# Read-out by direction, early merge products, reordered routing and a last sum on TensorE, in a hybrid backbone layer

## The edit

The read-out's groups hold one direction each, the backward direction (already on chip) first; squares have two buffers, and a tile is finished once both its directions are scaled. The merge's 16 gate products for its first channel tile run near the end of the read-out, into two banks that outlive it, and the merge's second set of weights is loaded there. The merge's last row sum moves into its last products, and the first three products of the output projection end the merge. The routing signals its first constant earlier, makes the token list by a product of its own, and the first gather starts on that list alone. Half of the first expert tile's scaling goes to VectorE. In the last sum, tiles 2 and 3 are added by TensorE (identity products accumulated in PSUM) in place of VectorE.

```diff
 read_out
-        GROUPS = [[(1, 2 * i), (0, 2 * i), (1, 2 * i + 1), (0, 2 * i + 1)] for i in range(KT // 2)]
+        GROUPS = [[(d, 4 * i + q) for q in range(4)] for d in (1, 0) for i in range(KT // 4)]
+        sqs = [later[:, 0:4 * SEQ].rearrange("p (q n) -> p q n", q=4), merged[:, 4:8, :]]
+        means = [sums[:, k * SEQ:k * SEQ + SEQ] for k in range(2)]
 sync
-                box(0)
                 sp.dma_start(y0[:, :, :, :].rearrange("p c k t -> p c (k t)"),
...
+                box(0)
+                box(1)
...
                 next_loads(sp)
+                sp.wait_ge(root_s, 8)
+                last_loads(sp)
 tensor
+                def ahead(a, b):
+                    if a == 0:
+                        pe.wait_ge(w_loaded, 16)
+                        pe.wait_ge(cen_s, 16)
+                    for n in range(a, b):
+                        pe.matmul(means[n // KT], w_first[:, n, :], g["hT"][:, n % KT, CTX:TOK], start=(n % KT == 0), stop=(n % KT == KT - 1))
+                for q in range(4):
+                    mean(0, q)
+                mean(1, 0)
+                mean(1, 1)
+                variances(0)
+                mean(1, 2)
+                mean(1, 3)
+                mean(2, 0)
+                mean(2, 1)
                 pool_step(0)
...
+                pool_step(6)
+                ahead(0, 2)
+                gates_of(2)
+                ahead(2, 4)
+                gates_of(3)
+                spread_roots(3, 0)
+                pool_step(7)
+                ahead(4, 5)
+                gates_of(4)
+                ahead(5, 7)
+                gates_of(5)
+                spread_roots(3, 1)
+                ahead(7, 9)
+                gates_of(6)
+                ahead(9, 11)
+                gates_of(7)
+                ahead(11, 2 * KT)
 vector
+                for i in range(3):
+                    centre(i)
+                for i in range(2):
+                    for half in range(2):
+                        scale(i, half)
+                centre(3)
+                for i in (2, 3):
+                    for half in range(2):
+                        scale(i, half)
+                        dve.drain()
+                        for v in range(2):
+                            finish(4 * (i - 2) + 2 * half + v)
 merge, tensor
+                        if src is None and m == 0:
+                            continue
                         for k in range(n):
+                            if m == KT - 1 and name == "rp" and k == HK:
+                                rest(m, ps[0][2])
...
-                rest(KT - 1, ps[0][0])
+                pe.wait_ge(w_out_loaded, 16)
+                for k in range(AHEAD):
+                    pe.matmul(sums[:, 0:512], merged[:, k, 0:P], w_out[:, k, 0:512], start=(k == 0), stop=False)
 project_out, tensor
-                    for k in range(KT):
+                    for k in range(AHEAD if t + h == 0 else 0, KT):
 route, gpsimd
                 line(rev[:, :], [[-1, 8]], 8)
+                pool.drain().then_inc(cst, 1)
...
-                pool.wait_ge(tok_s, 1)
                 for p in range(2):
+                    pool.wait_ge(tok_s, p + 1)
 route, tensor
+                    if q % NT == 0:
+                        pe.wait_ge(hot, q // NT + 1)
+                    last = pe.matmul(pt_tok[:, :], row_hot[:, q, :], entries[:, 0, q, :], start=(q == 0), stop=(q == 2 * NT - 1))
+                last.then_inc(listed, 1)
+                pe.wait_ge(hot, 3)
+                for q in range(2 * NT):
+                    last = pe.matmul(pt[:, :, :], row_hot[:, q, :], entries[:, 1:3, q, :], start=(q == 0), stop=(q == 2 * NT - 1))
 route, vector
+                of_tiles(0, tokid[:, 0, :])
                 dve.drain()
-                tt(row_hot, at[:, :].unsqueeze(2).to_broadcast([P, 2 * NT, P]), row_n[:, :].unsqueeze(1).to_broadcast([P, 2 * NT, P]), ALU.is_equal)
+                for j in range(2):
+                    half = slice(j * NT, (j + 1) * NT)
+                    tt(row_hot[:, half, :], at[:, half].unsqueeze(2).to_broadcast([P, NT, P]), row_n[:, :].unsqueeze(1).to_broadcast([P, NT, P]), ALU.is_equal)
+                    dve.drain().then_inc(hot, 1)
+                of_tiles(1, tokid[:, 1, :])
+                of_tiles(2, R["gate"][:, :, :].rearrange("p j t -> p (j t)"))
 experts, scalar and vector
-                    copy_xT(act, p % 2).then_inc(s["xT"], 1)
+                    copy_xT(act, p % 2, KT if p else KT // 2).then_inc(s["xT"], 1)
+                for k in range(KT // 2, KT):
+                    last = dve.tensor_scalar(xT[:, 0, k, :], p_x[:, k, :], fcols[:, 0, k:k + 1], fcols[:, 1, k:k + 1], ALU.mult, ALU.add)
 experts, tensor: the last sum
+                for t in range(VT, NT):
+                    pe.wait_ge(gath[t], 32)
+                    for h in range(2):
+                        for j in range(2):
+                            last = pe.matmul(sums[t][:, h * 512:h * 512 + 512], g["ident"], got[t][j][:, h * 512:h * 512 + 512], start=(j == 0), stop=(j == 1))
+                    last.then_inc(psum_s, 1)
```

More of the change, by code:

```diff
@@ L1031, in _ @@
                 box = lambda j: sp.dma_start(pb["box"][:, j, :, :], I["pool_box"][j]).then_inc(pb["boxed"][j], 16)
-                box(0)
                 sp.dma_start(y0[:, :, :, :].rearrange("p c k t -> p c (k t)"),
                              g["y_chunks"][0:1, :].rearrange("a (c p n) -> (a p) c n", c=LAT_CHUNKS, p=P)).then_inc(y_loaded, 16)
+                box(0)
+                box(1)
                 sp.dma_start(pb["pw"][:, :, :], I["pool_w"]).then_inc(pb["pw_loaded"], 16)
                 sp.dma_start(g2[:, :], I["g2"]).then_inc(loaded, 16)
-                for j in range(1, 4):
-                    box(j)
+                box(2)
+                box(3)
                 next_loads(sp)
+                sp.wait_ge(root_s, 8)
+                last_loads(sp)
             @block.tensor
@@ L1064, in mean @@
                         pe.wait_ge(cen_s, n - 1)
-                    pe.matmul(means[n % 2][:, :], g["mean_w"], tile(d, k), start=True, stop=True).then_inc(mean_s, 1)
+                    pe.matmul(means[n % 2], g["mean_w"], tile(d, k), start=True, stop=True).then_inc(mean_s, 1)
                 def variances(i):
@@ L1072, in variances @@
                     for q in range(4):
-                        last = pe.matmul(varis[ROWS[q], :], g["mean_w"][:, 48:80], sq[:, q, :], start=True, stop=True)
+                        last = pe.matmul(varis[ROWS[q], :], g["mean_w"][:, 48:80], sqs[i % 2][:, q, :], start=True, stop=True)
                     last.then_inc(var_s, 1)
@@ new lines, in _ @@
+                for q in range(4):
[7 more added lines that the diff above has]
+                mean(2, 1)
+                pool_step(0)
+                mean(2, 2)
+                mean(2, 3)
+                spread_roots(0, 0)
+                spread_roots(0, 1)
+                variances(1)
+                pool_step(1)
+                spread_roots(1, 0)
@@ new lines, in _ @@
+                spread_roots(1, 1)
+                variances(2)
+                pool_step(2)
+                pool_step(3)
+                for q in range(4):
+                    mean(3, q)
+                pool_step(4)
+                spread_roots(2, 0)
+                gates_of(0)
+                variances(3)
+                pool_step(5)
+                gates_of(1)
+                spread_roots(2, 1)
+                pool_step(6)
+                ahead(0, 2)
+                gates_of(2)
@@ L1118, in read_pool, with squares, inverse_roots @@
                         act.activation(py[:, j, :], pooled[n % 2][:, :], ACT.Copy, scale=chan[:, 41 + j:42 + j]).then_inc(pool_read, 1)
-                act.activation(b2[:, :], chan[:, 33:41], ACT.Copy, scale=2.0)
-                act.drain()
-                for k in range(KT):
[L1124 to L1127, removed]
+                def squares(i):
+                    if i >= 2:
+                        act.wait_ge(var_s, i - 1)
                     for q, (d, k) in enumerate(GROUPS[i]):
                         act.wait_ge(cen_s, 4 * i + q + 1)
-                        act.activation(by_chunk(sq[:, q, :]), tile(d, k), ACT.Square).then_inc(sq_s, 1)
-                        if i + q == 0:
-                            read_pool(0)
+                        act.activation(by_chunk(sqs[i % 2][:, q, :]), tile(d, k), ACT.Square).then_inc(sq_s, 1)
+                def inverse_roots(i):
                     act.wait_ge(var_s, i + 1)
@@ L1138, in _ @@
                     act.activation(rs[:, i % 2, :], rs[:, i % 2, :], ACT.Exp, scale=-0.5).then_inc(rs_s, 1)
-                    for n in reads:
-                        read_pool(n)
-                read_pool(7)
+                act.activation(b2[:, :], chan[:, 33:41], ACT.Copy, scale=2.0)
+                squares(0)
+                squares(1)
+                inverse_roots(0)
+                squares(2)
+                read_pool(0)
```

(100 more changed lines are left out.)

44 lines of the change are left out of this document (14 added, 30 removed).

## The computation

```
# read-out of the recurrence: both directions normalised per head of 64 channels
group_norm(y): (y - mean) * rsqrt(var + GN_EPS) * w + bias
rwkv_y = (group_norm(y_fwd) + bonus_fwd + group_norm(y_bwd) + bonus_bwd) * (sigmoid(xg) @ g2)
# merge and output projection
m = (sigmoid(h @ Wgp) * (pool_y @ pool_proj) + sigmoid(h @ Wgr) * (rwkv_y @ rwkv_proj)) @ w_out
h = h + gt1 * rmsnorm(m, g1)
# 32 experts, best group of 4, best 2 experts in it; then the sum of each token's two expert rows
y = sum_e gate[e] * (silu(f @ w_gate[e]) * (f @ w_up[e])) @ w_down[e]
out = h + gt2 * rmsnorm(y, g3)
```

## The kernel as it stood

| what | before |
|---|---|
| median time | 1476.37 us (1474.83 to 1479.36) |
| profiled execution, its time | 1479.76 us |
| profiled execution, its span | 1477.9 us |
| mean granted TensorE clock | 0.953 |
| TensorE busy | 1308.3 us (89%) |
| VectorE busy | 619.7 us |
| ScalarE busy | 574.0 us |
| read-out, from its first product to the merge's first | 823.7 to 893.3 us |
| merge, to the projection's first product | 893.3 to 1099.2 us |
| projection, to the routing's first instruction | 1099.2 to 1173.4 us |
| routing, to the first expert tile's transposes | 1173.4 to 1205.1 us |
| granted clock in the 37 us slices from 1145 and 1182 us | 0.7, 0.5 |
| DMA, share of time in the five slices from 1219 us | 9, 9, 9, 9, 9 tenths |

### Its profile

One profiled execution on the slowest core, in us unless ns is written; L12 is line 12 of the kernel. 1 busy time (PEld: TensorE's weight loads), 2 busy tenths in 40 slices (PEclk: granted clock), 3 DMA queues, 4 the chain that ended last, 5 costly groups with the idle time before them and its releaser, 6 DMA issues. The chain is left out here.

```text
span 1477.9 us, 37527 instructions
## 1 busy us (share of the span) xinstructions
PE 1308.3 (89%) x16496; PEld 788.3 (53%) x16496; DVE 619.7 (42%) x969; ACT 574.0 (39%) x958; POOL 232.6 (16%) x180
## 2 busy tenths in 40 slices
PE   4999999999899999999999789999999649988881
PEld 2455555554788888888888333444435423322220
DVE  1367776773555545455553273333331341110004
ACT  4244554551655566656554550000002303332222
POOL 0011122210322333333330000000000001111100
PEclk9899999999999999999999899999999759998996
DMA  9206655546222222222210606435328369999984
GB/s 376 108 26 169 179 174 164 178 117 194 76 86 78 75 75 82 82 76 75 80 54 11 249 0 256 178 122 199 141 85 340 141 279 384 423 423 423 424 329 190
DMA packets 106187, 263.11 MB, mean 178 GB/s; under 512 B 22691, under 2 KB 72099, under 8 KB 92723
## 3 DMA queue, kind: packets, MB, share of 16 engines
q1 hardware_dynamic: 101428, 252.44, 46.0%
q0 software_dynamic: 4608, 8.40, 1.5%
HBM read 224.09 MB, written 45.11 MB: 182 GB/s over the span
## 5 line engine op out<-in xcount | busy, mean ns | idle before, releaser
L380 PE MATMUL pr_ps<-hT,pr_w 128*128 128x512 f32 x384 | 170.5, 597 | 1.4 <-DVEq L99 1.4
L971 DVE COPY_PREDICATED rc_T<-masks_sb,rc_ps 128x512 f32<-128x512 uint32 x96 | 65.4, 731 | 153.7 <-PE rc_ps L760 153.7
L380 PEld LDWEIGHTS pr_ps<-hT,pr_w 128*128 128x128 f32 x384 | 71.6, 190 | 91.3 <-issue 89.0
L1249 PE MATMUL mg_ps<-hT,mg_w 128*128 128x512 f32 x256 | 112.6, 598 | 2.7 <-PEq L1028 2.7
L1249 PEld LDWEIGHTS mg_ps<-hT,mg_w 128*128 128x128 f32 x256 | 49.1, 192 | 65.1 <-issue 65.1
L1752 DVE TENSOR_TENSOR mg_w<-mg_w,ex_pgu 128x256 f32<-128x256 f32 x16 | 6.7, 421 | 175.7 <-ACT mg_w L1746 175.7
L1262 ACT ACTIVATE mg_sig<-mg_ps 128x512 f32<-128x512 f32 x16 | 9.6, 597 | 180.5 <-PE mg_ps L1249 180.5
L760 PE MATMUL rc_ps<-rc_T,rc_Z 64*64 64x64 f32 x3840 | 73.4, 221 | 6.9 <-issue 3.1
L911 ACT ACTIVATE rc_G<-rc_ps 128x512 f32<-128x512 f32 x120 | 66.4, 600 | 24.7 <-PE rc_ps L760 24.2
L733 PE MATMUL rc_ps<-masks_sb,rc_T 128*128 128x128 f32 x480 | 68.1, 282 | 5.6 <-DVE rc_Tf L969 5.3
L935 POOL TENSOR_TENSOR rc_Z<-rc_Z,masks_sb 64x512 f32<-64x512 f32 x48 | 65.3, 1360 | 43.5 <-ACT rc_Z L893 40.7
(11 more groups left out here) (356 smaller groups left out, 2615.3 us busy)
## 6 DMA issues: line engine op xcount, KB each, us to landing
bonus_sb<-in_ada_w SPq DMA_DIRECT2D x16, 1024.0 KB, 7.1
mg_w<-in_w_merge SPq DMA_DIRECT2D x8, 1792.0 KB, 7.2
pr_w<-in_w_prep SPq DMA_DIRECT2D x8, 1664.0 KB, 9.9
kr_chunks<-pr_KR SPq DMA_DIRECT2D x16, 768.0 KB, 4.2
bk_chunks<-pr_BK SPq DMA_DIRECT2D x16, 768.0 KB, 6.6
rc_BK<-bk_chunks SPq DMA_DIRECT2D x24, 512.0 KB, 4.2
rc_KR<-kr_chunks SPq DMA_DIRECT2D x24, 512.0 KB, 4.3
rwkv_y<-in_w_experts SPq DMA_DIRECT2D x5, 2048.0 KB
```

What stands on the lines that cost most here:

```text
L380: last = pe.matmul(lat_bank[:, :], wv[:, j * KT + kt, :], hT[:, kt, lat], start=(kt == 0), stop=(kt == KT - 1))
L971: dve.copy_predicated(T[u][:, d, :, :, :].rearrange("p q b t -> p b q t"), level(int(s[1:]), d), by_side).then_inc(dve_s, 1)
L1249: last = pe.matmul(ps[u][j][:, :], w[:, u, w0 + k, :], rhs, start=(k == 0), stop=(k == n - 1))
```

## Measured

Run time went down by 0.93%.

The changed kernel took 1463.92 us (median of ten runs, 1459.29 to 1472.6), the kernel before 1478.45 us (ten runs, 1474.66 to 1487.0). The ratio is 0.9907, with a 95% interval of 0.9884 to 0.9931: 10 to 17 us less. The profiled execution took 1462.19 us, its span 1460.3 us against 1477.9 us before, and TensorE's mean granted clock was 0.963 against 0.953.

What follows compares the result with a forecast made beforehand. TensorE bounds read-out, merge and projection; from routing on, small VectorE steps and the first expert pair gate the weight stream, which sets the end. Minus 12, 3.6, 2.2, 1.4, plus 0.5: minus 18.7, so 1458 us, range 1450 to 1468.

Steps and rivals of the forecast that it cites:

- The new read-out fills TensorE's waits at the start, and with the products inside gets only 3 us longer: Read-out: the new order fills two early TensorE idle times and takes in 16 merge products; counted 3 us longer.
- The merge gets 15 us shorter: Merge: 16 products costing 13.97 us leave it, and its first ran slowly; 15 us shorter, minus 12 with the read-out.
- the joint to the projection 3.6 us: Merge to projection: the last row sum moves forward and three products (2.6 us) fill the gap; minus 3.6 us.
- Routing, 2.2 us: Routing: splitting the list product, which took 3.73 us, and releasing the first constants early gives about minus 2.2 us.
- Sharing the first tile's scaling, 1.4 us: First expert tile: its scaling, 2.90 us on ScalarE, is shared with VectorE; minus 1.4 us.
- Last sum, a loss of 0.5 us: Last sum: two adds of about 1.14 us leave VectorE, each tile needs four products behind its gather; plus 0.5 us.
- The way that was named to end slower: Read-out waits keep TensorE's clock low, doubling some 28 us of products, last sum slow too; 1486 us; slower 0.03.

## Afterwards

### Why the prediction was right, and where its terms were off

The prediction was 1458 us with a range of 1450 to 1468 and minus 18.7 us; measured were 1463.92 us and, by the ratio, minus 10 to 17 us. The time lies in the range; the gain was smaller than forecast, 14.5 us by the medians. Of the 6 us by which the time missed, 2.1 us come from its starting point: a median of three runs, 1476.37 us, where ten runs gave 1478.45 us.

The main cause of the gain is that 16 gate products of the merge now run in the read-out, for the most part in time in which TensorE stood idle there. They take 13.9 us on TensorE. With them the last part of the read-out took 24.68 us and without them 20.58 us, so they cost 4.1 us there: TensorE's idle time in that part went from 6.40 to 0.25 us, and its granted clock from 0.82 to 1.00. With the products put back into the merge, and all else as in the changed kernel, the merge took 206.2 instead of 191.1 us and the whole gain was gone (ratio to the kernel before 0.9997, interval 0.9973 to 1.002).

- **The new read-out fills TensorE's waits at the start, and with the products inside gets only 3 us longer.** The length was about right in the two profiles, 71.68 us against 69.57 us, and 2 us too short by two other kernels with the same read-out, 74.56 and 74.98 us. The step that failed is that filling those waits gains time. With the new order but without the early products the read-out took 72.0 us. Starting with the direction that is on chip removes the waits of 2.5 us and more for the first loads, but opens others: 1.48 us twice for VectorE, 2.41 us for ScalarE's inverse roots, up to 2.63 us for the finishing steps. In sum TensorE stood idle for 12.1 us instead of 15.0, but took 59.9 us instead of 54.6 for the same products, at a lower granted clock (0.86 against 0.90 over the stage). What the order does is to gather VectorE's finishing of all eight channel tiles at the end, between which TensorE has room: the same products, early but in the old order with most of them at its end, cost 9.5 us instead of 4.1, and the kernel took 0.9933 of the kernel before (0.9901 to 0.9965). Order and early products are worth more together than the sum of each alone.
- **The merge gets 15 us shorter, and the joint to the projection 3.6 us.** Measured over merge and projection together: 17.9 us of the 18.6 (205.94 + 74.16 to 191.08 + 71.12). With the products put back into the merge the two stages took 277.4 us, which parts the terms: 15.2 us for the products, as priced, and 2.7 us for the joint. The joint's 3.6 us counted the 1 us of the last row sum as saved, but that product only moves; what could go is the idle time of 2.84 us, of which 0.30 us are left. TensorE is busy for 190.73 of the merge's 191.08 us, so products taken out of it come off in full. The Trainium skill, in "Perfetto Trace Analysis", section Optimization Strategy, says that where the most contended engine changes over a kernel, interleaving such regimes may help; the traces here agree: TensorE binds the merge, and in the last part of the read-out without the products VectorE is the busier engine, 17.05 us of 20.58 against TensorE's 14.18.
- **Routing, 2.2 us:** it was 1.6 us (31.67 to 30.04), and 30.1 to 30.3 us in the four other kernels. The list product started 2 us earlier in the stage.
- **Sharing the first tile's scaling, 1.4 us:** the scaling fell from 2.90 to 1.51 us as priced, but the stretch up to the end of the gate and up products fell only from 13.80 to 13.52 us, since those products went from 8.9 to 10.0 us with more of them at the lower granted clock (0.69 to 0.66 over the stretch). Over six kernels the stretch took 13.80 and 14.46 us without the split and 13.19 to 13.55 us with it, so the gain lies between 0.25 and 1.3 us.
- **Last sum, a loss of 0.5 us:** this term was mis-sized; it was 2.6 us (25.11 to 27.74), and lies between 1.4 and 2.8 us over all six kernels. TensorE had done nothing for 15.69 us since the last expert product, its first tile took 6.19 us at mostly the lower level of 1.2 GHz against 3.45 us for the second, and both stood behind a gather that landed 13.7 us after the scatter. The last tile's root then waits for both. With VectorE adding all four tiles the stretch took 24.94 us. The row of 1.14 us in the chain of waits before, which was read as an add, is a wait of VectorE during which the add runs; the add itself takes 1.22 us, so what leaves VectorE was read about right.
- **Not in the sum:** the expert stream ran 1.3 us faster, and stages ahead of the change 1.2 us faster in the profiled execution. The prediction had neither, no run shows their cause, and their 2.5 us make up for part of the terms that were counted too large; that is luck. The way that was named to end slower, a read-out at the lower clock, came about in part: its first part took 47.0, 49.9, 50.3 and 51.5 us in four kernels with the same instructions there, at granted clocks of 0.95, 0.90, 0.88 and 0.87. The changed kernel's own profile is the best of these. With a read-out of some 74.8 us, as in the two other kernels, the 17.6 us of the profiles would be 14.5 us (17.6 less 3.1), as much as the difference of the medians (1478.45 to 1463.92). That the read-out is what lies between the two is not shown, as only one execution of each kernel was profiled.

The terms are sums over stages; that read-out, merge and the rest can be added up is supported by two totals. The changes outside read-out and merge add to minus 3.6 us (3.0 + 1.6 + 0.3 + 1.3, less 2.6). The order alone adds 2.5 us in the read-out and 0.3 in the merge, so minus 0.8 us in all, against minus 0.4 by its ratio of 0.9997; the early products alone add 9.9 and take 14.9, so minus 8.6 us in all, against minus 9.9 by their ratio. Both lie inside the intervals of the ratios.

### What to carry to other kernels

Look for work of the next stage, bound by one engine, that needs nothing from the present stage, and place it where that engine waits in the present one; then price it by what the present stage gets longer, not by its own length. Reordering a stage to remove a wait is worth little if the wait only moves: judge the order by the stage's length with nothing put in. Work that fills waits can also keep the clock up for what stands beside it, as the 0.82 and 1.00 of the read-out's last part show. TensorE after a long idle time was a poor helper for a short tail here: price such work at the lower clock, 6.19 us here against 3.45 us.

### What the runs showed of the hardware

TensorE's granted clock fell inside stages in which it was busy for most of the time. The kernel with the last sum put back on VectorE has the changed kernel's read-out; in its first part TensorE was busy for 44.13 of 49.88 us at a granted clock of 0.90, and the timeline has:

```profile
856.54 1.13 PE L1087 MATMUL ro_root<-mg_w 32*128 32x512 f32 x4 [1.48 <-DVE pool_space L1218]
...
871.26 1.54 PE L1087 MATMUL ro_root<-mg_w 32*128 32x512 f32 x4 [2.41 <-ACT mg_w L1176]
872.74 2.08 PE L1095 MATMUL ro_gates<-xg_sb,ro_g 128*128 128x512 f32 x2
...
879.51 1.02 PE L1095 MATMUL ro_gates<-xg_sb,ro_g 128*128 128x512 f32 x2
```

A gate product took 2.08 us in the row behind a wait of 2.41 us, and 1.02 us some 7 us later; that is a factor of two, as between the two levels of 1.2 and 2.4 GHz. The changed kernel's profile has the same two waits, of 1.48 and 2.41 us, and there the product behind the second took 1.13 us:

```profile
859.94 1.28 ACT L1176 ACT_TABLE_LOAD   x1
...
861.92 1.13 PE L1087 MATMUL ro_root<-mg_w 32*128 32x512 f32 x4 [2.41 <-ACT mg_w L1176]
862.98 1.13 PE L1095 MATMUL ro_gates<-xg_sb,ro_g 128*128 128x512 f32 x2
```

The same instruction order can thus cost 3 us more or less in one read-out (47.0 against 49.9 and 50.3 us for its first part). The first of these rows shows that 1.28 of the 2.41 us of the longer wait are a load of a function table on ScalarE, between the logarithm and the exponential that make the inverse roots.
